# Gate groups finished bank by bank, page logits ahead of a low part, value pieces behind their units

### What does this kernel compute?

```python
xn = rmsnorm(x, w['norm_mix_pre'])
z = jnp.einsum('ntd,de->nte', xn, w['w_in'])
...
gates = jax.nn.sigmoid(z[..., OFF_G:].reshape(N, T, N_BRANCH, D_MODEL))
...
merged = (gates[:, :, 0] * jnp.einsum('nte,ed->ntd', o_a, w['p_a'])
          + gates[:, :, 1] * jnp.einsum('nte,ed->ntd', o_b, w['p_b'])
          + gates[:, :, 2] * jnp.einsum('nte,ed->ntd', o_c, w['p_c'])
          + gates[:, :, 3] * jnp.einsum('nte,ed->ntd', o_d, w['p_d']))
x = x + rmsnorm(jnp.einsum('ntd,de->nte', merged, w['w_o']), w['norm_mix_post'])
hn = rmsnorm(x, w['norm_ffn_pre'])
f, new['conv'] = conv_ffn(hn, conv_hist, w['w_up'], w['conv_w'], w['conv_b'], w['w_down'])
x = x + rmsnorm(f, w['norm_ffn_post'])
```

### What was edited?

The sigmoid of a group becomes four, one for each bank. The first and the last unit of a group run all their matmuls of one bank before the next bank; the last unit signals after each of its first three banks, and the first unit of the next group waits bank by bank for the sigmoid that read the bank. On VectorE the work on logits and page selection stands ahead of the low part of its step, and `select_b` moves up to the step of `logits_b`; the exponentials and the probabilities of the pages move in ScalarE's order. Value pieces that stood inside a unit run behind it, and the output piece comes one unit later.

```diff
         def sigmoid(g):
-            e.wait_ge(unit_done, U_MIX + 4 * g + 4)
             if g:
                 e.wait_ge(sig_saved, 16 * g)
-            e.activation(sig[:, :, :], ps[:, 4:8, 0:TOK], ACT.Sigmoid).then_inc(sig_ready, 1)
+            for c in range(4):
+                if c < 3:
+                    e.wait_ge(bank_done, 3 * g + c + 1)
+                else:
+                    e.wait_ge(unit_done, U_MIX + 4 * g + 4)
+                e.activation(sig[:, c, :], ps[:, 4 + c, 0:TOK], ACT.Sigmoid).then_inc(sig_ready, 1)
...
+            if 2 * v == B_AT + 4 * NB + 4:
+                probs_b()
             gate_hi(v + 2)
             if 2 * v == B_AT:
                 exp_a()
                 probs_a()
-            if 2 * v == B_AT + 4 * NB + 2:
+            if 2 * v == B_AT + 4 * NB:
                 exp_b()
-                probs_b()
...
-            gate_lo(v + 2)
             if 2 * v == B_AT:
                 logits_a()
-            if 2 * v == B_AT + 2:
-                weights_a()
             if 2 * v == B_AT + 4 * NB:
                 logits_b(0)
                 logits_b(1)
-            if 2 * v == B_AT + 4 * NB + 2:
                 select_b()
+            if 2 * v == B_AT + 4 * NB + 4:
                 probs_b()
+            gate_lo(v + 2)
+            if 2 * v == B_AT + 2:
+                weights_a()
...
-            if 2 * v == OUT_AT + 2:
+            if 2 * v == OUT_AT + 4:
                 out()
...
+        def inside(s):
+            if s < V_AT:
+                piece(s)
+        def behind(s):
+            if s > V_AT:
+                piece(s - 1)
+            piece(s)
...
-            if s == OUT_AT + 2:
+            if s == OUT_AT + 4:
                 outputs()
+        def unit_by_bank(no, v):
+            u, _, _, s = no
+            first, last, k0 = v % 4 == 0, v % 4 == 3, 4 * (v % 4)
+            e.wait_ge(lo_ready, u + 1)
+            for c in range(4):
+                if c == 2:
+                    inside(2 * v)
+                if first and v:
+                    e.wait_ge(sig_ready, v - 4 + c + 1)
+                cols = slice(c * P, c * P + P)
+                dst = ps[:, 4 + c, 0:TOK]
+                for r in range(SEG):
+                    e.matmul(dst, w_hi[s][:, r, cols], xn_hi[:, k0 + r, :], start=first and r == 0, stop=False)
+                    e.matmul(dst, w_hi[s][:, r, cols], xn_lo[:, k0 + r, :], start=False, stop=False)
+                    mm = e.matmul(dst, w_lo[s][:, r, cols], xn_hi[:, k0 + r, :], start=False,
+                                  stop=last and r == SEG - 1)
+                if last and c < 3:
+                    mm.then_inc(bank_done, 1)
+            mm.then_inc(unit_done, 1)
...
         for v in range(N_GATE):
-            if v and v % 4 == 0:
-                e.wait_ge(sig_ready, v // 4)
-            unit(unit_no(U_MIX, 16, 0, v), xn_hi, xn_lo, 4 * (v % 4), 1, v % 4 == 0, v % 4 == 3,
-                 between=lambda: piece(2 * v))
-            piece(2 * v + 1)
+            no = unit_no(U_MIX, 16, 0, v)
+            if v % 4 in (0, 3):
+                unit_by_bank(no, v)
+            else:
+                unit(no, xn_hi, xn_lo, 4 * (v % 4), 1, False, False, between=lambda: inside(2 * v))
+            behind(2 * v + 1)
```

More of the change, by code:

```diff
@@ L323, in build @@
     hi_ready, lo_ready, unit_done = sem("hi_ready"), sem("lo_ready"), sem("unit_done")
+    bank_done = sem("bank_done")
     turned_even, turned_odd = sem("turned_even"), sem("turned_odd")
@@ L604, in _ @@
             if v % 4 == 3:
-                sp.wait_ge(sig_ready, v // 4 + 1)
+                sp.wait_ge(sig_ready, v + 1)
                 sp.dma_start(sig_dram.ap()[v // 4], sig[:, :, :]).then_inc(sig_saved, 16)
@@ L2216, in _ @@
             if p == 1:
-                e.wait_ge(sig_ready, N_PROJ)
+                e.wait_ge(sig_ready, N_GATE)
             if p >= 2:
```

### Where does the old version spend its time?

The page is one execution under the profiler, slowest core; times in us unless marked ns, Lnnn a source line. Parts: engine busy times, 40 slices in busy tenths (PEclk is TensorE's granted clock), DMA queues, the critical chain, the costliest instruction groups (busy, mean ns, idle before and its releaser), DMA issues.

```text
span 2030.7 us, 36137 instructions
## 1 busy us (share of the span) xinstructions
PE 1951.8 (96%) x15208; PEld 1882.3 (93%) x15208; DVE 1045.5 (51%) x1032; ACT 696.2 (34%) x559; POOL 68.3 (3%) x204
## 2 busy tenths in 40 slices
PE   8999996899998999999999999999999999999997
PEld 6999995798887888899999999999999999999997
DVE  6333334333434333335753676575575575575575
ACT  4333333334333222234334443333333333333332
POOL 0000002000000000000010020000000000000001
PEclk9999997899999999999999999999999999999998
DMA  7445522686775888546675345556566566566542
GB/s 276 163 165 164 192 78 72 197 247 206 260 239 162 274 278 274 185 158 245 241 241 167 122 146 166 167 176 222 196 211 222 196 211 222 196 212 216 201 162 63
DMA packets 194608, 395.53 MB, mean 195 GB/s; under 512 B 10761, under 2 KB 34337, under 8 KB 193035
## 3 DMA queue, kind: packets, MB, share of 16 engines
q1 hardware_dynamic: 189420, 358.88, 53.7%
q10 hardware_dynamic: 4567, 32.23, 3.8%
q0 software_dynamic: 528, 3.08, 0.5%
HBM read 374.37 MB, written 47.09 MB: 208 GB/s over the span
## 4 chain that ended last, share of the span: by engine, by line
PE 89%; DVE 6%; ACT 3%; issue 1%; DMA 0%; SPq 0%; ACTq 0%; DVEq 0%
PE ps L1792 27%; PE ps L1794 27%; PE ps L1793 27%; PE ps L1771 3%; DVE w_lo L1158 2%; ACT w_hi L801 1%; ACT sig L955 1%; PE ps L2088 1%; PE ps L2146 1%; PE ps L1800 0%; PE ps L1990 0%; DVE hc L1648 0%; DMA w_raw<-in_w_in 0%; PE ps L1776 0%; DVE m_T L1753 0%
## 5 line engine op out<-in xcount | busy, mean ns | idle before, releaser
L1158 DVE TENSOR_TENSOR w_lo<-w_raw,w_hi 128x2048 fp32r<-128x2048 f32 (+1 forms) x272 | 614.8, 2260 | 718.8 <-ACT w_hi L801 718.7
L1792 PE MATMUL ps<-xn_hi,w_hi 128*128 128x288 f32 x3104 | 927.1, 299 | 21.6 <-ACT sig L955 11.5
L1794 PE MATMUL ps<-xn_hi,w_lo 128*128 128x288 f32 x3104 | 918.9, 296 | 0.0
L1793 PE MATMUL ps<-xn_lo,w_hi 128*128 128x288 f32 x3104 | 917.8, 296 | 0.0
L801 ACT ACTIVATE w_hi<-w_raw 128x2048 fp32r<-128x2048 f32 (+1 forms) x272 | 514.3, 1891 | 935.4 <-PE ps L1794 925.4
L1792 PEld LDWEIGHTS ps<-xn_hi,w_hi 128*128 128x128 f32 x3104 | 586.4, 189 | 36.0 <-issue 16.4
L1793 PEld LDWEIGHTS ps<-xn_lo,w_hi 128*128 128x128 f32 x3104 | 586.5, 189 | 0.0
L1794 PEld LDWEIGHTS ps<-xn_hi,w_lo 128*128 128x128 f32 x3104 | 586.0, 189 | 0.0
L1794 PE MATMUL ps<-act_hi,w_lo 128*128 128x288 f32 x640 | 188.8, 295 | 0.0
L1793 PE MATMUL ps<-act_lo,w_hi 128*128 128x288 f32 x640 | 188.4, 294 | 0.0
L1792 PE MATMUL ps<-act_hi,w_hi 128*128 128x288 f32 x640 | 188.2, 294 | 0.0
(11 more groups left out here) (315 smaller groups left out, 1364.8 us busy)
## 6 DMA issues: line engine op xcount, KB each, us to landing
w_raw<-in_w_in SPq DMA_DIRECT2D x104, 1024.0 KB, 5.9
w_raw<-in_w_up SPq DMA_DIRECT2D x88, 1024.0 KB, 5.0
w_raw<-in_w_down SPq DMA_DIRECT2D x44, 1024.0 KB, 5.1
k_page<-in_cache_k SPq DMA_DIRECT2D x64, 256.0 KB, 3.2
v_page<-in_cache_v SPq DMA_DIRECT2D x64, 256.0 KB, 4.5
w_raw<-in_w_o SPq DMA_DIRECT2D x16, 1024.0 KB, 5.1
out<-in_cache_win ACTq DMA_DIRECT2D x32, 512.0 KB, 4.2
sig_dram<-sig SPq DMA_DIRECT2D x16, 576.0 KB, 3.2
```

Of the source, the lines that this page charges most:

```text
L1158: e.tensor_tensor(w_lo[s][:, 0:k, 0:n], w_raw[slot][:, 0:k, 0:n], w_hi[s][:, 0:k, 0:n].bitcast(F32), ALU.subtract).then_inc(lo_ready, 1)
L1792: e.matmul(dst, w_hi[s][:, r, cols], x_hi[:, k0 + r, :], start=first and r == 0, stop=False)
L1793: e.matmul(dst, w_hi[s][:, r, cols], x_lo[:, k0 + r, :], start=False, stop=False)
L1794: mm = e.matmul(dst, w_lo[s][:, r, cols], x_hi[:, k0 + r, :], start=False, stop=last and r == k - 1)
```

### How fast was the old version?

| what | value |
|---|---|
| time, median of 3 runs (lowest to highest) | 2029.7 us (2029.44 to 2031.9) |
| profiled execution: its time, its span | 2032.5 us, 2030.7 us |
| TensorE matmul busy | 1951.8 us, 96% |
| VectorE busy | 1045.5 us, 51% |
| ScalarE busy | 696.2 us, 34% |
| chain that ended last, TensorE's share | 89% |
| mean granted TensorE clock | 0.981 |

### What did the forecast say?

TensorE was taken to bound the kernel from about 390 to 940 us, so its starved time counts. Savings 13.5 + 7.2 + 2.1 + 1.0 + 1.6 + 0.7 = 26 us, less 1 to 2 us, gave 2005 us, range 2000 to 2014.

### What happened to the run time?

New time over old: 0.9873, so faster.

The kernel after takes 2003.05 us (median of 4 runs, 2001.68 to 2006.01) against 2029.57 us (4 runs, 2026.08 to 2031.9): a ratio of 0.9873, 95% interval 0.9855 to 0.9891. It is 26.5 us, or 1.3%, faster. Seven further executions of the kernel before, taken together with the first four experiments, have a median of 2031.56 us (2025.12 to 2034.65); the experiments are compared with these.

A forecast was written before the change was run, and what follows sets the result against it.

The forecast's parts named there:

- the group boundary: Every fourth gate unit, TensorE waiting for one sigmoid over four banks: about nine full boundaries at 1.4 us plus a little, 13.5 us saved.
- the wait for the page exponentials: Gate stage: 5.8 us wait removed whole, plus 1.3 us for twelve matmuls at 0.24 us pitch behind it, 7.2 in all.
- The wait for `oa`: TensorE's wait for the sample tokens' attention result, ahead of the output piece: goes likewise, 2.1 us saved.
- The wait for `L_a`: TensorE's wait for the exponentials of the window logits, in the same view: goes too, 1.0 us saved.
- the moved value pieces: Gate stage: eight entries into value pieces fewer, at some 0.2 us each, 1.6 us saved.
- the first projection's second unit: Projections: this unit gets its weights about 0.7 us earlier.
- about 90 bank waits and signals: Cost of the new waits and signals, with a low part that may come late once: 1 to 2 us against the gain.
- twelve matmuls in a row into one bank: The 32 reordered units: pitch 0.15 instead of 0.13 us would cost 31 us, giving 2036 us; chance of slower 0.03.

The follow-up runs named there:

- the first four experiments: Bank order alone in the kernel before, 2017.42 us; in the kernel after: bank order undone, 2012.44; page softmax at its old place, 2013.19, and that with its pause filled, 2006.62.

### Why was the prediction right, and which terms were off?

The forecast was 2005 us with a range of 2000 to 2014, and 2003.05 us were measured. The main cause, and the largest single part of the 26.5 us, is the group boundary. Before, TensorE stood still at the end of each group of four gate units (48 matmuls each, adding up in the same four banks) until one sigmoid had read all four banks; with the banks finished one by one, three sigmoids run under the unit that fills them and the last one under the next unit. The bank order put alone into the kernel before took 2017.42 us against 2031.56, 14.1 us less, and the fifteen gaps between groups shrank by 14.2 us. Next comes the wait for the page exponentials, 8.24 us in the trace.

- The boundary, right in its sum, and in part by luck. The prediction took about nine full boundaries at 1.4 us, 12.6 us, and 0.9 us for the six that key pieces (small attention matmuls behind the unit) half hide, 13.5 us in all; 14.2 us were measured. But with the bank order alone seven gaps gave 1.38 us each and two only 0.28, as a page piece stands in them, together 10.2 us, while the six half-hidden ones gave 4.0 us: two errors, 2.4 us too many and 3.1 too few, nearly cancel. It was right not to take the 11.5 us of the idle row: the start-to-start gap of 1.51 us against 0.13 us carried the number.
- The wait for the page exponentials, 7.2 us predicted, 8.24 us in the trace. The wait vanished as forecast, with the logits ahead of the low part of the weights; the exponentials, which the prediction had ending about when TensorE needs them, ended 4.8 us earlier than that, and the low part brought no new wait. The missing 1 us is the nine transposes right behind the wait, which ran at half the clock too: 1.83 us to the next matmul instead of 0.90. With the old page order put back the price was 7.4 us, since the clock came back sooner; so this term has no fixed size.
- The wait for `oa`, the attention result that the output piece turns, was predicted at its idle row, 2.1 us, and was the term with the largest error of its own: the unit that had held the output piece got 4.1 us shorter (3.9 us net of what the piece costs where it stands now). The prediction had charged slow matmuls to the long wait and not to this one. With the output piece alone put back at its old place the unit again took 10.32 us instead of 6.23, with thirteen matmuls at a pitch of 0.24 us behind a wait of 2.12 us.
- That pauses set this pace, and not something else at those places, is shown by filling the long one: 19 matmuls with no use, put into the pause of the old page order, left the end of the exponentials where it was, kept the granted clock at 1.00 in a 12 us stretch where it had been 0.72, and made the unit 1.36 us shorter, with its matmuls at 0.13 us again.
- The small terms came out near their forecasts, in the traces alone, as no run had them by themselves. The wait for `L_a` (the exponentials of the window logits) was predicted at 1.0 us and its unit got 1.25 us shorter; the moved value pieces, 1.6 us predicted, gave 1.5 us; the first projection's second unit, 0.7 us predicted: the pause ahead of it fell from 1.84 to 1.17 us.
- Of the 1 to 2 us charged for about 90 bank waits and signals little showed. A unit at a group's end takes 6.26 us with its banks in turn and 6.22 in the old order, some 0.6 us for sixteen; one at a group's start takes 6.27 us, and 6.33 when it began behind a wait, which gives about as much back. That is also the answer to the way in which the prediction saw the kernel end slower, twelve matmuls in a row into one bank at 0.15 us: the pitch stayed 0.13 us.

The forecast of 2005 us came closer than its terms deserve. The profiled pair gives 28.9 us in the gate units alone and 30.8 us in the span, against a sum of 26. Against the seven further runs of the kernel before, 2031.56 us, the kernel after is 28.5 us faster. Part of the surplus is the terms above that were too small: 0.7 us at the boundaries, 1.0 us at the page exponentials and 1.8 us at `oa`. Another part is that pair's luck: in the projections, TensorE's granted clock was 0.93 from 960 to 986 us of the trace before and 1.00 in the same stage after, behind pauses of the same length. That is 1.5 us of the difference, and it is not shown to be the change's doing: in the seven traces such a fall of the clock came once in five, twice in one and never in one.

The gains do not add. With only the bank order taken back the kernel took 2012.44 us, 9 us above the kernel after and not 14: value pieces that now stand behind a unit cover the sigmoid at two boundaries whole and at two in part, 2.8 us of the 14.2. The other 2 us are not accounted for by the boundaries.

### What carries over to other kernels?

Where a reader has to empty several banks before the next group, finish the banks one after another and let the reader follow bank by bank: the order of the matmuls cost next to nothing here (6.26 against 6.22 us for a unit), and TensorE waited for none of the readings. Price a wait of TensorE by the time from the last matmul before it to the point where the old pitch is back, never by its idle row alone: 2.12 us in the row were 4.1 us in that unit here. Where two parts of a change may cover the same wait, measure one part alone and one part undone: here they gave 14 and 9 us.

### What did the runs show of the hardware that was not expected?

- A pause of 2.4 us between matmuls (860.57 to 862.98 us before, 835.15 to 837.57 us with the output piece put back) was followed by matmuls at half the clock in all three kernels whose output piece had its old place (granted clock 0.50 from 863.1 to 866.3 us before, and from 838.3 to 841.5 us with the piece put back). The pauses of 1.5 us at the old boundaries never were.
- The fall can come behind the pause: in one of these runs the first matmuls after it, from 837.98 us on, started 0.13 us apart and from 838.29 us on 0.24.
- Pauses of 2.25 us in the projections, the same three in each kernel, lowered the clock once in the trace before, never in the trace after, twice with the bank order undone and once in each of the other four traces, 7 times in 21 pauses; each time cost about 1.5 us. The first gate unit, which begins at half the clock in every kernel, took between 8.76 and 10.23 us, by when the clock came back, and the gate stage itself began between 386.2 and 391.5 us. Single runs of the kernel before lie between 2025.12 and 2034.65 us; such differences are a likely part of that, which no run here takes apart.
